# A 32-byte tile moves from behind the tables to in front of the normed activations

### What does this kernel compute?

```python
# first block
h = rms_norm(x, norm1_w) * (1.0 + scale1) + shift1
proj = h @ w_in                       # q, k, v, xBC, z, dt, gates
...
merged = g_attn * (attn @ w_attn_out) + g_ssd * (ssd @ w_ssd_out)
x = x + gate1 * (merged @ w_o)
h2 = rms_norm(x, norm2_w) * (1.0 + scale2) + shift2
x = x + gate2 * (square(relu(h2 @ w_mlp1)) @ w_mlp2)
# second block
u = rms_norm_2(x, norm1_w_2)
proj = u @ w_in_2                     # two kinds of attention
...
h = x + mix @ w_out_2
u2 = rms_norm_2(h, norm2_w_2)
h = h + (silu(u2 @ w_gate) * (u2 @ w_up)) @ w_down
```

### Which lines change?

`gsel` is placed in front of `hhi` and not behind `grp`. So `hhi`, `hlo`, `xres`, `cols`, `tabs`, `dtk`, `dta`, `aneg`, `dec`, `rq`, `rqs` and `grp`, and what lies on top of the tables, of `dta` and of `rq` (`csr`, `st`, `cbb`, `sqs0`, `ind`, `dsel`), begin 32 bytes higher in each partition. `ngsel`, `acc` and the arena keep their addresses, and the weight ring too. By the sizes, `hhi` was at byte 75328 and is at 75360; `tabs` was at 102560 and is at 102592.

```diff
     epsc = place("epsc", [P, 1], f32)
     onec = place("onec", [P, 1], f32)
+    gsel = place("gsel", [P, NG], f32)
     hhi = place("hhi", [P, KD, T], f32r)
     hlo = place("hlo", [P, KD, T], f32r)
     xres = place("xres", [P, KD, T], f32)
...
     grp = place("grp", [P, 2, 3 * HD], f32r)
-    gsel = place("gsel", [P, NG], f32)
     ngsel = place("ngsel", [P, NG], f32r)
     acc = place("acc", [P, 2, 512], f32)
     A0 = here[0]
```

### What does the profiler show before the change?

The page is one execution under the profiler, slowest core; times in us unless marked ns, Lnnn a source line. Parts: engine busy times, 40 slices in busy tenths (PEclk is TensorE's granted clock), DMA queues, the critical chain, the costliest instruction groups (busy, mean ns, idle before and its releaser), DMA issues.

```text
span 956.1 us, 18288 instructions
## 1 busy us (share of the span) xinstructions
PE 925.2 (97%) x7536; PEld 887.8 (93%) x7536; DVE 666.8 (70%) x915; ACT 506.2 (53%) x686; POOL 91.3 (10%) x66
## 2 busy tenths in 40 slices
PE   4999899899999999999999999999998999999998
PEld 4899899788887889999999999999997999999998
DVE  6754999888589998687866555444785766666642
ACT  2385644666787684345555443444567554444331
POOL 0000255100246431000000000000000000000000
PEclk9999999999999999999999999998999999999999
DMA  9664444656521226674855655544331345555650
GB/s 376 250 225 173 151 160 174 220 182 238 190 97 46 89 93 221 227 265 147 295 185 179 211 182 176 177 169 162 133 133 45 133 138 191 197 179 175 224 195 23
DMA packets 25085, 168.01 MB, mean 176 GB/s; under 512 B 2868, under 2 KB 4532, under 8 KB 5048
## 3 DMA queue, kind: packets, MB, share of 16 engines
q1 hardware_dynamic: 23760, 164.90, 49.8%
q10 hardware_dynamic: 1256, 2.12, 0.7%
HBM read 165.95 MB, written 1.06 MB: 175 GB/s over the span
## 4 chain that ended last, share of the span: by engine, by line
PE 86%; DVE 6%; ACT 4%; DMA 2%; issue 1%; SPq 0%; DVEq 0%; ACTq 0%
PE bank L1798 85%; DVE wlo L1070 1%; DMA adas<-w_stream 1%; DVE cvt L1267 1%; DVE acc L1112 1%; ACT whi L569 1%; PE bank L2049 1%; DMA raw<-w_stream 1%; PE bank L2073 0%; ACT kw__111 L799 0%; ACT sp L887 0%; ACT sp L893 0%; DVE kw__111 L1375 0%; ACT sp L885 0%; PE bank L2336 0%
## 5 line engine op out<-in xcount | busy, mean ns | idle before, releaser
L1798 PE MATMUL bank<-hhi,whi 128*128 128x256 f32 (+1 forms) x1364 | 390.1, 287 | 2.2 <-DVE cvt L1267 2.1
L1798 PE MATMUL bank<-hhi,wlo 128*128 128x256 f32 (+1 forms) x1352 | 378.8, 280 | 0.0
L1798 PE MATMUL bank<-hlo,whi 128*128 128x256 f32 (+1 forms) x1352 | 378.8, 280 | 0.0
L1070 DVE TENSOR_TENSOR wlo<-raw,whi 128x2048 fp32r<-128x2048 f32 (+1 forms) x131 | 300.1, 2291 | 111.6 <-ACT whi L569 109.5
L569 ACT ACTIVATE whi<-raw 128x2048 fp32r<-128x2048 f32 (+1 forms) x132 | 250.5, 1898 | 99.3 <-PE bank L1798 75.6
L1798 PEld LDWEIGHTS bank<-hhi,whi 128*128 128x128 f32 (+1 forms) x1364 | 257.6, 190 | 9.0 <-issue 8.0
L1798 PEld LDWEIGHTS bank<-hhi,wlo 128*128 128x128 f32 (+1 forms) x1352 | 256.7, 190 | 0.0
L1798 PEld LDWEIGHTS bank<-hlo,whi 128*128 128x128 f32 (+1 forms) x1352 | 254.7, 188 | 1.0 <-issue 0.6
L1798 PE MATMUL bank<-fhi,whi 128*128 128x256 f32 x432 | 121.4, 281 | 0.0
L1798 PE MATMUL bank<-flo,whi 128*128 128x256 f32 x432 | 121.4, 281 | 0.0
L1798 PE MATMUL bank<-fhi,wlo 128*128 128x256 f32 x432 | 121.4, 281 | 0.0
(11 more groups left out here) (289 smaller groups left out, 1363.6 us busy)
## 6 DMA issues: line engine op xcount, KB each, us to landing
raw<-w_stream SPq DMA_DIRECT2D x147, 1024.0 KB, 5.0
adas<-w_stream SPq DMA_DIRECT2D x8, 1024.0 KB, 8.7
xres<-x_t SPq DMA_DIRECT2D x1, 1024.0 KB, 10.2
out<-oute SPq DMA_DIRECT2D x8, 128.0 KB, 3.9
tabs<-tabs_in_dram ACTq DMA_DIRECT2D x1, 641.0 KB, 4.6
tabs<-tabs_in_dram ACTq DMA_DIRECT2D x1, 512.0 KB, 3.6
hankel<-bucket_rows ACTq DMA_DIRECT2D x1, 512.0 KB, 5.9
cols<-cols_in_dram ACTq DMA_DIRECT2D x1, 325.0 KB, 8.1
```

What stands on the lines that cost most here:

```text
L1070: nc.vector.tensor_tensor(out=wlo[:, c % RING, 0:n], in0=raw[:, r % RING, 0:n], in1=whi[:, c % RING, 0:n].bitcast(f32), op=ALU.subtract)\
L1798: return nc.tensor.matmul(out, lhsT, rhs, start=start, stop=stop)
```

### How fast was the old version?

| | |
|---|---|
| time, median of 3 runs | 956.49 us (951.11 to 959.09) |
| the profiled execution's own time | 957.91 us |
| span of the profile | 956.1 us |
| TensorE matmuls | 925.2 us busy (97%), 7536 instructions |
| TensorE weight loads | 887.8 us busy (93%) |
| VectorE | 666.8 us busy (70%) |
| ScalarE | 506.2 us busy (53%) |
| GpSimd | 91.3 us busy (10%) |
| granted TensorE clock, mean | 0.993 |

### Faster or slower?

New time over old: 1.0086, so slower.

| | before | changed |
|---|---|---|
| time, median of 12 runs each | 951.36 us (946.70 to 959.09) | 959.52 us (956.46 to 963.18) |
| ratio | 1 | 1.0086, 95% interval 1.0056 to 1.0115 |
| span of the profile | 956.1 us | 957.2 us |
| TensorE matmuls, busy | 925.2 us | 926.8 us |

The changed kernel is slower by 0.9%.

A forecast was written before the change was run, and what follows sets the result against it. The prediction took TensorE to bound the kernel, with the matmul helper at 85% of the chain. Its terms summed to 0, a microsecond or two either way, giving 957 us, range 947 to 984.

The forecast's parts named there:

- TensorE bounds the stage: Whole kernel: the matmul helper holds 85% of the chain that ended last, every other entry 1% or less.
- one nanosecond a matmul: Weight product, some 4,050 matmuls streaming hhi and hlo: each ns on every one is worth 4.05 us, 0.42% of the time.
- the moved small tiles and tables: Evictions and elementwise work on the moved tiles: a microsecond or two either way.
- a start 32 bytes off costs nothing: Streamed operands starting 32 bytes past a multiple of 64: no penalty seen in existing 274 ns records, so 0 us.
- two small forms: Identity streamed against rqx from 32 past, xcv against st from a multiple of 64: 128 f32 columns, 274 ns mean records.
- 0.118 us was the spacing before: Matmuls streaming hhi and hlo: they follow one another at 0.118 us, so hold about 478 us, half the span.
- The way to slower that was named: Rows of hhi and hlo: half-filled end pieces cost 6.6 ns x 4,050 = 27 us, 983 us; slower by over 1%, chance 0.33.
- Collisions with the weight loads: Tables, now on a multiple of 64: too few matmuls for 1% unless these ease; faster by over 1%, chance 0.12.

### Why was the prediction right in the time and wrong in a step?

The measured loss of 0.9% is the cost of a changed distance between the streamed activations and the weights. The matmuls of 256 columns that stream the normed activations (some 4,050, half the span) followed each other at 113.3 or 117.8 ns before, 116.4 in the mean of the trace. Moved by 32 bytes against an unmoved weight ring they follow at 118.3, and never at 113.3. From these two traces 1.9 ns x 4,044 is 7.7 us, and the medians went from 951.36 to 959.52 us. With the activations put back alone the kernel took 950.88 us (ratio 0.9994), and steps of 113.3 ns were back; with them moved alone 957.2 us (ratio 1.015). With the weight ring moved by 64 bytes and no activation touched it took 970.91 us (ratio 1.0289).

- That TensorE bounds the stage, that no other engine's work is on the path, and that one nanosecond a matmul is worth about 4 us: this held, and it carries the result. The change cost 1.9 such nanoseconds from the one trace to the other.
- That the moved small tiles and tables add no more than a microsecond or two: nothing speaks against it, since with all of them moved and the activations put back the ratio was 0.9994 (0.9932 to 1.0056); but that resolves some 5 us and not two.
- That a start 32 bytes off costs nothing, so that the sum is 0: this is the step that failed. It was read from records of 274 ns for two small forms, one of which streams from 32 past a multiple of 64. Such a record is a latency. The large form's record also moved by 1 ns only, 287 to 288, while its spacing lost 1.9 ns in the mean. And the two small forms have 128 columns of f32, so they were no sample of the form that matters. By the remainder that counts, that of the distance from the weights by 128 bytes, they lie at 96 and 32, so neither shows what is lost when 64 is left.
- That 0.118 us was the spacing before: it was read from one train, the slow kind. The next train in the same stretch ran at 113.3 ns, and it is this faster rate that the change takes away.
- The way to slower that was named, one more fetch of 16 columns or 6.6 ns on each matmul and 983 us, was the wrong mechanism as well as too dear. With every moved tile shifted by 64 bytes, and so on its old remainder by 64, the kernel took 962.02 us, slower than with the 32. The remainder by 64 of the streamed tile is not what counts, and no run shows a fetch of 16 columns. Collisions with the weight loads were named, but only for the tables and only as a way to faster.
- The time, 957 us forecast and 959.52 measured, was met in part by luck: the forecast began from a median of three runs, 956.49 us, and twelve runs have 951.36. From there a sum of 0 gives 951 us and misses by 8.

What was shown is that the relative place decides. With the change kept and the weight ring moved by the same 32 bytes, the matmuls that stream the activations stepped at 113.3 or 117.8 ns again, 115.1 in the mean, while the streamed tiles of the arena, which had not moved, lost their steps of 113 and 114 ns (492 of 2,241 in the kernel before, none there). Other engines are not needed for it. In the changed kernel 210 of the steps of hhi and hlo have no instruction of VectorE, ScalarE or GpSimd within 0.3 us to either side, and their mean is 118.3 ns like that of all. With the ring moved by 64 bytes, 74 steps of fhi have neither such an instruction nor a DMA packet near them and a mean of 118.7 ns, where such steps took 117.8 in the kernel before. What is left is TensorE's own reading of the two tiles. How its weight load and the streamed row get in each other's way is argued only.

### What carries over to other kernels?

Where matmuls follow each other back to back, take the spacing of starts from the timeline, over several trains, before any change of an address; neither a record's length nor one train tells the rate. When a tile is added or moved, look at where the streamed operand then begins relative to the weights, by 128 bytes: for these matmuls a distance of 64 was the best of four, and it is kept when both move together. A time that depends on which of two rates each train falls into needs more than three runs.

### What did the runs show of the hardware?

The spacing of float32r matmuls of 256 columns at the full clock, by the distance of the streamed block from the weight block (remainder by 128 bytes), read from the timelines (from 480 to 515 and from 560 to 600 us the granted clock is 1.00 in all of these traces):

| distance | spacings seen | kernel |
|---|---|---|
| 64 | 113.3 or 117.8 ns | before; the pair put back; the change with the ring moved along |
| 96 | 118.3 ns | the change |
| 32 | 117.3 or 118.7 ns, a train of mdhi 120.0 | the pair moved alone; the arena's operands with the ring moved along |
| 0 | 118.7 or 120.0 ns | all moved by 64; the ring moved by 64 |

The mean steps of hhi and hlo over whole traces fall in the same order: 115.1 to 116.4 ns at 64, 117.9 at 32, 118.3 at 96, 118.9 and 119.8 at 0.

At a distance of 64 a train settles on one of two rates within a few matmuls and keeps it, through the whole loop over w_mlp1 in some runs: the same addresses gave 117.8 ns there in the profile of before and 113.3 with the activations put back. The two loops over fhi, which lie at 64 in the kernel before and in the changed one, stepped at 117.8 ns in both profiles, and at 113.4 with the pair moved alone and with everything moved by 64, though fhi had moved in none of them: 4.4 ns x 1,294 steps are 5.7 us, as much as two thirds of what the change costs. That would explain why the kernel before scatters from 946.70 to 959.09 us, and down to 938.86 beside the experiments, where the changed one stays within 956.46 to 963.18. What sends a train to one rate or the other was not found.

The Trainium skill, page "SBUF — State Buffer", section "Who interferes with whom", gives TensorE two independent read ports, one for the streamed operand and one for the weight load, and says that it never waits on anyone. The steps of 118.3 ns with the other engines idle agree with the second statement. With the first these runs differ: moving the weights by 64 bytes, and no streamed tile, took the loop over fhi from 117.8 to 120.0 ns a step and the kernel's ratio to 1.0289, so the two reads are not independent in rate, at least for weights that are being loaded for every matmul.
